# No idle products on TensorE at the four norms that stand between stages

### What is the reference?

```python
def rmsnorm_2(x, g):
    y = x * lax.rsqrt(jnp.mean(x * x, axis=-1, keepdims=True) + RMS_EPS)
    return y * g

x = rmsnorm(h, g_final)                      # norm 4, end of the first block
for i in range(DEPTH_2):
    g = norm_g[i]
    hn = rmsnorm_2(x, g[0])                  # norms 5 and 11
    m = fox_attention(hn, ...) if i == 0 else short_conv(hn, ...)
    x = x + rmsnorm_2(m, g[1])               # norms 6 and 12
    f = sq_relu_mlp(rmsnorm_2(x, g[2]), w_up[i], w_down[i])   # 7 and 13
    x = x + rmsnorm_2(f, g[3])               # 8 and 14
    gate = jax.nn.sigmoid(rmsnorm_2(x, g[4]) @ w_ple_gate[i]) # 9 and 15
    e = (p[i] @ w_ple_proj[i]) * gate
    x = x + rmsnorm_2(e, g[5])               # norm 10 (i = 0)
```

### What was edited?

The idle products of the four norms are left out, with the wait for the bank that they were written into (the group behind the norm waits for its banks itself). The sums, the spread and their waits stay as they are.

```diff
-            def idle(u0, n):
-
-                for _ in range(n):
-                    pe.matmul(ps[:, BANK[u0], :], ident_r[:], ident_r[:].unsqueeze(1).to_broadcast([P, QB, P]), start=True, stop=True)
-
-            def between(n, u0, sums, tiles):
-
-                bank_here(u0)
-                if sums[0]:
-                    idle(u0, sums[0])
+            def between(n):
                 first_sums(n)
-                if sums[1]:
-                    idle(u0, sums[1])
                 last_sums(n)
-                idle(u0, 2)
                 norm_spread(n)
-                idle(u0, tiles)
-
-            between(4, U["forget"], (5, 4), 6)
+
+            between(4)
...
-            between(6, U["mlp1_up0"], (0, 0), 10)
+            between(6)
...
-            between(10, U["conv3"], (7, 2), 10)
+            between(10)
...
-            between(12, U["mlp2_up0"], (0, 1), 8)
+            between(12)
```

### What did one profiled run look like?

One profiled execution on the slowest core, in us unless ns is written; L12 is line 12 of the kernel. 1 busy time (PEld: TensorE's weight loads), 2 busy tenths in 40 slices (PEclk: granted clock), 3 DMA queues, 4 the chain that ended last, 5 costly groups with the idle time before them and its releaser, 6 DMA issues.

```text
span 2130.7 us, 24862 instructions
## 1 busy us (share of the span) xinstructions
PE 2105.4 (99%) x9927; PEld 1721.5 (81%) x9927; DVE 1004.6 (47%) x1735; ACT 877.8 (41%) x1341; POOL 958.6 (45%) x451
## 2 busy tenths in 40 slices
PE   9999999999999999999999999999999999999998
PEld 7877778888888888777778888888888888888886
DVE  5888776255525235667654331315643254223134
ACT  5444455344424254555544332324522344223244
POOL 5632224444444455533344444445544454444446
PEclk9999999999999999999999999999999999999999
DMA  4421112233323332433232333332233323333222
GB/s 163 149 81 49 50 50 89 90 109 99 99 93 97 97 110 89 132 107 123 85 89 89 99 99 95 94 98 85 94 94 95 99 79 99 99 99 92 97 89 80
DMA packets 62563, 203.76 MB, mean 96 GB/s; under 512 B 6624, under 2 KB 12896, under 8 KB 62448
## 3 DMA queue, kind: packets, MB, share of 16 engines
q1 hardware_dynamic: 52992, 189.81, 28.3%
q10 hardware_dynamic: 9456, 12.36, 1.9%
HBM read 200.01 MB, written 2.13 MB: 95 GB/s over the span
## 4 chain that ended last, share of the span: by engine, by line
PE 91%; DVE 5%; ACT 3%; issue 1%; DMA 0%; POOL 0%; DVEq 0%; ACTq 0%; POOLq 0%
PE ps L528 28%; PE ps L530 28%; PE ps L529 28%; PE ps L722 1%; PE ps L732 1%; PE ps L740 1%; PE ps L624 1%; DVE xg_lo L1192 1%; DVE ps L1717 0%; PE ps L609 0%; PE ps L1023 0%; PE ps L1024 0%; DVE ps L1230 0%; DVE pt_lo L1172 0%; ACT w_hi L1842 0%
## 5 line engine op out<-in xcount | busy, mean ns | idle before, releaser
L466 POOL TENSOR_TENSOR w_lo<-w_raw,w_hi 128x1024 fp32r<-128x1024 f32 x352 | 855.1, 2431 | 1135.9 <-ACT w_hi L1842 1135.8
L528 PE MATMUL ps<-xg_hi,w_hi 128*128 128x512 f32 x1688 | 673.0, 399 | 5.7 <-POOL w_lo L480 2.6
L530 PE MATMUL ps<-xg_hi,w_lo 128*128 128x512 f32 x1688 | 658.8, 390 | 0.0
L529 PE MATMUL ps<-xg_lo,w_hi 128*128 128x512 f32 x1688 | 658.6, 390 | 0.0
L1842 ACT ACTIVATE w_hi<-w_raw 128x1024 fp32r<-128x1024 f32 x352 | 372.6, 1059 | 623.7 <-PE ps L530 618.5
L528 PEld LDWEIGHTS ps<-xg_hi,w_hi 128*128 128x128 f32 x1688 | 317.3, 188 | 82.6 <-issue 13.2
L530 PEld LDWEIGHTS ps<-xg_hi,w_lo 128*128 128x128 f32 x1688 | 317.3, 188 | 68.0
L529 PEld LDWEIGHTS ps<-xg_lo,w_hi 128*128 128x128 f32 x1688 | 317.6, 188 | 60.8
L528 PE MATMUL ps<-h_hi,w_hi 128*128 128x512 f32 x688 | 267.6, 389 | 0.0
L529 PE MATMUL ps<-h_lo,w_hi 128*128 128x512 f32 x688 | 267.6, 389 | 0.0
L530 PE MATMUL ps<-h_hi,w_lo 128*128 128x512 f32 x688 | 267.6, 389 | 0.0
(11 more groups left out here) (332 smaller groups left out, 2377.5 us busy)
## 6 DMA issues: line engine op xcount, KB each, us to landing
w_raw<-in_weights SPq DMA_DIRECT2D x352, 512.0 KB, 3.5
gate_row<-c_dram ACTq DMA_DIRECT2D x8, 512.0 KB, 4.1
gate_row<-c_dram ACTq DMA_DIRECT2D x8, 384.0 KB, 4.0
gate_row<-c_dram ACTq DMA_DIRECT2D x8, 256.0 KB, 3.4
out_x<-mixed SPq DMA_DIRECT2D x8, 256.0 KB, 2.1
resid<-in_x SPq DMA_DIRECT2D x3, 512.0 KB, 8.1
p_raw<-in_p ACTq DMA_DIRECT2D x3, 512.0 KB, 3.5
gate_row<-c_dram ACTq DMA_DIRECT2D x8, 128.0 KB, 3.3
```

What stands on the lines that cost most here:

```text
L466: pool.tensor_tensor(w_lo[:, slot, :], w_raw[:, u % RAW, :], w_hi[:, slot, :].bitcast(F32), ALU.subtract).then_inc(w_ready, 1)
L528: pe.matmul(o, w, x, start=start, stop=False)
L529: pe.matmul(o, w, xl, start=False, stop=False)
L530: return pe.matmul(o, wl, x, start=False, stop=stop)
```

### How fast was the old version?

| what | value |
|---|---|
| time, median of 3 runs | 2135.94 us (2135.52 to 2136.35) |
| profiled execution | 2132.49 us, its span 2130.7 us |
| TensorE products, busy | 2105.4 us (99% of the span), 9927 |
| VectorE, ScalarE, GpSimd, busy | 1004.6, 877.8, 958.6 us |
| chain that ended last | PE 91%, DVE 5%, ACT 3%, issue 1% |
| idle products (line 944) | 61, mean 393 ns each, first at 831.5, last from 1706.1 us |

### What did the forecast say?

The prediction took TensorE, 99% busy, to bound the kernel: three clock falls at 2.3 us each, less 0.5 us saved on the chains, made 6.4 us more, so 2142.3 us, with a range of 2135.3 to 2146.5 us.

### Did it help?

The kernel needs nearly the same time, 0.42% more.

Without the idle products the kernel took 2143.45 us (median of 5 runs, 2140.59 to 2146.89) against 2135.52 us before (5 runs), 7.9 us slower by the medians. The ratio over all runs is 1.0042, with a 95% interval of 1.0031 to 1.0053, that is 6.6 to 11.3 us.

What follows compares the result with a forecast made beforehand.

Steps and rivals of the forecast that it cites:

- at most 0.1 to 0.3 us at each norm: At the four norms: taking the idle products out shortens each serial chain by this much, some 0.5 us in all.
- two to four falls: Norms at which the clock was expected to fall without idle products; three were reckoned, 3 x 2.3 - 0.5 = 6.4 us.
- the two short norms of 6 us: Norms whose stretch from sums to group is about 6 us; a fall of the clock was expected less surely there.
- the way out that the forecast named: At the norms, sums and spread hold the clock at 2.4 GHz, only 0.5 us is won: 2135.4 us; faster 0.04.
- The forecast's 2.3 us at each norm: Cost of one clock fall: about 1.7 us in the group behind, 0.5 to 1 us in slow sums and spread.
- the slow stretch at the start of the kernel: After a 2.60 us wait for a weight, the clock fell to 1.2 GHz until 11 us, costing TensorE 1.7 us.
- the term: The cost forecast for one clock fall at a norm, 2.3 us.
- the count: The number of norms at which the forecast reckoned with a clock fall: three, from an expected two to four.
- bound by TensorE: In the group behind each norm: TensorE sets the time, so all of a fall's loss reaches the kernel's end.

### Why was the prediction right?

The forecast was 2142.3 us, 6 to 7 us slower, because TensorE's clock would fall in the waits; the kernel took 2143.45 us, 7.9 us slower by the medians (interval of the ratio: 0.31 to 0.53%).

**The main cause is the clock.** Without the idle products TensorE's granted clock fell from 2.4 to 1.2 GHz at all four norms, for 10.2, 6.8, 6.8 and 6.8 us, and products of 512 columns started 0.43 us apart instead of 0.23. Counted from a norm's first sums (its first products on TensorE) to the first sums of the norm behind it, the four lost 3.30, 1.58, 1.61 and 1.36 us, 7.85 us in all, against 7.9 us between the medians. That it is the clock and not the waits is shown by one wait met twice: at norm 6 TensorE waited 2.37 us for the next stage's first high half, in the changed kernel with a fall (1.58 us lost) and, with idle products only ahead of the spread, with the clock at 2.4 GHz (31.71 us against 31.73 us before, nothing lost). Idle products put back in part bring part of the time back: the kernel loses 2.7 us with those behind the spread alone, and 4.9 us with those ahead of it alone.

**What is not on the path.** The forecast said that taking the idle products out would save at most 0.1 to 0.3 us at each norm. Where the clock held with part of them gone, 0.02 us were saved at norm 6 (those behind the spread left out) and 0.20 us at norm 12 (those ahead of it left out). TensorE waits there for sums, a root, its inverse and a high half made by other engines, and the fill ended about when the wait did.

**How often it falls.** The forecast took two to four falls and reckoned with three, doubtful at the two short norms of 6 us. It fell at all four, the short ones too. The sums and the spread alone did not hold it at any of the eight norms traced without idle products (four in the kernel after, four in kernels that leave them out at two norms only); the way out that the forecast named, that they would, did not come about.

**What a fall costs.** The forecast's 2.3 us at each norm came from 1.7 us, the loss in the slow stretch at the start of the kernel, and 0.5 to 1 us for slow sums and spreads. Measured on average: 1.96 us. Of the 7.85 us, 5.28 are lost from the group's first product to the next sums (1.74, 1.49, 0.95 and 1.10 us at the four norms), and 2.57 from the first sums to the group's first product; 1.56 of the latter at norm 4 alone, where the clock fell before the second sums (1.87 us instead of 1.05) and the spread (2.08 instead of 1.16). So the term was a little too large and the count too small, and the two errors offset each other in part. That the term came so near is partly luck: it was read from 3.4 us of dense products at half clock, while the falls here lasted 6.8 and 10.2 us, a part of them in waits, where there was nothing to slow.

**That it reaches the end.** The forecast said that the group behind the norm is bound by TensorE, so that all of the loss reaches the end. That holds only in the main. In the groups behind norms 6, 10 and 12 the kernel after, compared product by product, falls back to 8.57, 10.19 and 11.51 us behind the kernel before (all earlier losses included), and is 8.14, 9.68 and 11.05 us behind at the next sums: 0.4 to 0.5 us is made up each time. The reason is that the kernel before is held up there too, for the low half of the second tile, which VectorE makes. Its row behind norm 10:

```profile
1528.12 0.50 PE L528 MATMUL ps<-xg_hi,w_hi 128*128 128x512 f32 x1 [0.18 <-DVE xg_lo L1192]
```

The 7.85 us are what was left after that. Behind the next sums next to none of it was made up: at norm 10 the kernel after is still 8.07 us behind, at norm 12 9.68 us, and at the end of the span 11.0 us.

The Trainium skill says on its page "TensorE: Matmul & The Clock Gate", in the section "What's actually happening", that "the default state is throttled, and activity releases the throttle". The traces agree: in the kernel after the clock fell among the sums at norm 4 and in the spread at the other three norms, and came back each time among the dense products behind them, at norm 4 at 846.6 us. The same page gives, in the section "Wait — 56ns, not 53.3ns?", 426.7 ns from start to start of products at 512 columns with the low clock and 215.7 ns with the high one. Here it is 0.43 us, which agrees, and 0.23 us, which is a little more.

### What carries over to other kernels?

A wait of TensorE can cost more than its length: look at the granted clock and at the spacing of the products behind it, since one fall cost 0.6 to 3.8 us at a norm here, while the open wait itself cost nothing. Idle products that fit into a wait which other engines set cost next to nothing while the clock is high (0.20 us at most at a norm here), and their gain is the clock behind them. Those behind the spread, just ahead of the dense group, were worth more here: 2.7 us lost with these 34 alone, 4.9 us with only the 27 ahead of it, 7.9 us with none. In the traces a clock that fell earlier came back while they ran. Time such a change over several runs, and read each place's clock in the trace, since a single pair of traces can differ by falls elsewhere.

### What was not expected?

**The idle products do not hold the clock for sure.** With all of them in place at a norm it still fell at norms 6 and 12 of the kernel that leaves them out at norms 4 and 10 only, and at norm 10 of the one that leaves them out at norms 6 and 12 only; each fall lasted 3.4 us and cost 0.64 to 0.79 us, against 6.8 us and more, and 1.36 to 3.30 us, without any. So they make a fall rarer and shorter. With only those ahead of the spread it fell at norm 4 before a wait stood open, and cost 3.78 us.

**The same wait can go either way, without any change to it.** In the attention stage TensorE waits for a tile of VectorE's in both kernels. Its timeline there in the kernel before:

```profile
1039.61 0.47 PE L528 MATMUL ps<-fo_hi,w_hi 128*128 128x512 f32 x1 [2.36 <-DVE tile_a L1166]
```

and in the kernel after, with the clock of the stretch behind it:

```profile
1044.70 0.77 PE L528 MATMUL ps<-fo_hi,w_hi 128*128 128x512 f32 x1 [2.35 <-DVE tile_a L1153]
1045.27 0.63 PE L529 MATMUL ps<-fo_lo,w_hi 128*128 128x512 f32 x1
```

```profile
1045.00:1047.00 2.00, 2.00 (x6) 1.52 (x6) 1.24 (x3) 0.68 (x4) 2.00 (x3) 0.50 0.00 0
```

Waits of 2.36 and 2.35 us; the second came with a fall, and the later trace fell back there by another 1.5 us (from 5.1 to 6.6 us behind the one before). The clock fell at this place in the traces of all five changed kernels, also in the one that leaves out idle products at norms 6 and 12 only, which is the kernel before up to that point; so the trace of the kernel before, without this fall, may be the exception. What decides it in a given run was not tried.

The runs of the kernel before spread over 5.6 us (2132.21 to 2137.81 us in 27), and their mean granted clocks fit such falls in the main: the four runs at 0.999 took 2132.21 to 2133.87 us, the fourteen at 0.997 2133.48 to 2137.81 us. No trace shows where the slower ones lost it.

**The clock column can miss a fall at the start.** The kernel after ran its first products 0.43 us apart, though the column of granted clocks shows 1.00 there:

```profile
8.19 0.63 PE L529 MATMUL ps<-xg_lo,w_hi 128*128 128x512 f32 x1
8.62 0.63 PE L530 MATMUL ps<-xg_hi,w_lo 128*128 128x512 f32 x1
```

They keep that spacing until 13.7 us, against 11.0 us before, which put the trace 1.5 us behind well ahead of the change. With the 1.5 us in the attention stage that accounts for 3.0 of the 3.15 us by which the two spans differ beyond the four norms (11.0 us in all).
